# Edges of a two-layer decoder trunk: parameter loads, modulation, tables and the last norm in another order

## The chip, the core and the metric

The kernel runs on one core of a Trainium2 chip. The core has five engines with an instruction stream each: TensorE (PE, with its weight loads as PEld), VectorE (DVE), ScalarE (ACT), GpSimd (POOL) and SyncE (SP), and sixteen DMA engines that serve the queues of all of them. Engines wait for each other on semaphores. The metric is the device time of one execution in microseconds (us); less is better.

## The reference

Two layers over 256 tokens of width 1024, in fp32, then a final RMSNorm. Each layer has a mixer of three head groups and a mixture of 64 experts, and both parts are modulated by a condition `c`:

```python
for l in range(DEPTH):
    mod = c_act @ ada_w[l] + ada_b[l]
    sh_m, sc_m, g_m, sh_f, sc_f, g_f = jnp.split(mod, N_ADA, axis=-1)
    h = modulate(rms_norm(x, norm_mix_w[l]), sh_m, sc_m)
    mix = hybrid_mixer(h, w_in[l], ...)
    x = x + g_m[:, None, :] * mix
    h = modulate(rms_norm(x, norm_ffn_w[l]), sh_f, sc_f)
    ffn = moe_ffn(h, router_w[l], ...)
    x = x + g_f[:, None, :] * ffn
return rms_norm(x, final_norm_w)
```

`modulate(h, shift, scale)` is `h * (1 + scale) + shift`. The mixer projects `h` by `w_in` (1024 by 5648) and splits the columns among Mamba-2 (SSD), HGRN2 and RG-LRU; their outputs are joined and projected by `w_out`. HGRN2 needs, for each pair of positions, the decay `exp(b_t - b_s)` of a running sum `b`. RG-LRU has two gates, `r = sigmoid(.. + ba)` and `i = sigmoid(.. + bx)`, and a recurrence over positions.

## The kernel before

The program is written by hand, engine by engine, with one block for each; the order on an engine is that of its block, and every order between engines is a semaphore. The 256 tokens are two tiles (`TT` = 2) of 128 partitions. Weights stream by SyncE's queue through `ring`, six slots of 1 MB, each refilled when PE has used it; in the expert part a second six slots join.

**Start.** SyncE issues eight loads of 1 MB, the first two thirds of the first modulation weights (`ada_first`, L515), and right behind them the projection weights (`ring`, L521). ScalarE loads `c`, `x` and the constants, norms the two tiles (`rms`, L595 square and L597 root), and then issues the seventeen small loads of layer 0's parameters (`small_params`, L576 to L583, into `prow` and `pall`). PE turns the normed rows (`turn`, L1543), multiplies `c` by the modulation weights in eight units (`ada_unit`, L1512), turns the parameters (`params_turn`, L1527, into bank 5), and brings the modulation's shift and scale into columns (`ada_cols`, L1520). VectorE stands between them: `normed`; `params_now` (L985, L987), which waits for all seventeen loads; the bias add (L1084); `modulation` (L992, L993), which makes the columns `modc`; `modulated` (L978; ScalarE does the other half at L605), which writes `hT`; a memset of `bd`; two casts; and the copy of the turned parameters `pcol` (L1097). PE waits for `modc`, `pcol` and all of `hT` before its first projection (`project`, L1580). GpSimd streams the other modulation weights (`ada_w`) beside the mixer.

**Levels.** HGRN2's decay is done in eight levels. For level i VectorE makes the exponent (`level_in`, L1245, L1246), ScalarE takes the exponential (`decay(i)`, L746), VectorE multiplies queries and keys by it (`level_out`, L1254, L1255), PE multiplies the two (`level(i)`, L1811) and VectorE takes the result by a mask (`take`, L1263). PE's third level is `level(2)`, which needs `decay(2)`. Among these stand RG-LRU's gates on ScalarE: eight sigmoids (L754), which PE waits for before the first output projection (`project_out(0)`, L1823), four tanh (L760) and four exponentials (L763).

**Experts.** Steps of 1, 2 or 4 experts, eight of four in each layer, with gate and up (L1611), down (L1664), and a scatter (L1675) into four accumulator banks. After the last scatter of a layer VectorE gates the sums and adds them to `x` (L1475, L1479).

**Into layer 1** the same functions run as at the start: norms, `modulation`, turns, `modulated`, memset, `pcol`. **At the end** ScalarE squares both tiles (L838) and takes both roots in one instruction (L840), VectorE takes the reciprocal, multiplies both tiles by it (L1486), multiplies both by the norm weights `fnw` (L1490), and SyncE stores both in one DMA (L553). A function that ScalarE's current table does not hold gets an `ACT_TABLE_LOAD` ahead of it.

## Time and profile before

| | |
|---|---|
| runs, median (lowest to highest) | 1763.2 us (1755.47 to 1766.01), 3 runs |
| profiled execution: time, span | 1763.34 us, 1761.5 us |
| busy share of the span | PE 91%, DVE 30%, ACT 21%, POOL 4% |
| mean granted TensorE clock | 0.949 of 2.4 GHz |
| chain that ended last | PE 73%, DMA 14%, DVE 7%, ACT 3%, issue 2% |

The time is the device's; the span is from the first to the last instruction of the same execution. "Idle before, releaser" in a row of the trace, as `[4.66 <-DVE y L1255]`, is how long the engine stood still ahead of the instruction and what ended that. The chain is followed back from the last instruction, at each step to what released it. Line numbers are those of the kernel before.

### The profile page before, as it was taken

How to read it: one execution, taken by the hardware profiler on the slowest of the kernel's cores; microseconds unless marked ns; L12 is line 12 of the kernel's file. 1: busy time of each engine (PE TensorE's matmuls, PEld its weight loads, DVE VectorE, ACT ScalarE, POOL GpSimd, SP SyncE). 2: the span in 40 equal slices, each digit the busy share in tenths (PEclk: the TensorE clock that was granted, in tenths of full speed). 3: DMA queues.
4: the chain of work that ended last, by engine and by line, in shares of the span. 5: the costliest groups of instructions: out<-in, count | busy, mean ns of one | idle time of the engine just before them, and what ended most of it. 6: DMA issues, size and time to landing. Idle time of an engine off the chain costs nothing.

```text
span 1761.5 us, 22315 instructions
## 1 busy us (share of the span) xinstructions
PE 1601.3 (91%) x8046; PEld 933.8 (53%) x8047; DVE 529.2 (30%) x1096; ACT 368.3 (21%) x706; POOL 71.3 (4%) x245
## 2 busy tenths in 40 slices
PE   4999998989989999888979999898998999888984
PEld 2767785454434444443457788655444444344442
DVE  1412167343322222212234213763322222211213
ACT  1124235121111111111121233512111111111111
POOL 0111100000021000000000000000002100000000
PEclk8999999989999999999979999997999999999998
DMA  9876741187999999999967643206699999999994
GB/s 366 290 281 243 261 143 54 38 303 247 400 408 410 391 410 409 409 409 409 405 186 267 200 159 120 82 29 224 233 400 409 409 396 402 409 405 409 409 407 171
DMA packets 177474, 528.87 MB, mean 300 GB/s; under 512 B 18768, under 2 KB 64056, under 8 KB 173264
## 3 DMA queue, kind: packets, MB, share of 16 engines
q1 hardware_dynamic: 163856, 481.47, 72.0%
q0 software_dynamic: 8064, 42.00, 6.1%
q10 hardware_dynamic: 5440, 3.90, 0.7%
q8 instruction: 69, 1.13, 0.3%
q14 instruction: 45, 0.37, 0.1%
HBM read 526.27 MB, written 1.05 MB: 299 GB/s over the span
## 4 chain that ended last, share of the span: by engine, by line
PE 73%; DMA 14%; DVE 7%; ACT 3%; issue 2%; ACTq 0%; SPq 0%; DVEq 0%
PE pb L1611 18%; PE pb L1664 13%; PE pb L1580 10%; PE pb L1675 5%; PE pb L1622 5%; PE pb L1574 5%; PE pb L1823 4%; DMA ring_rest<-in_exp_down 4%; DMA ring_first<-in_exp_down 4%; DMA ring<-in_exp_down 4%; PE pb L1512 2%; PE pb L1596 2%; DMA ada_w<-in_ada_w 1%; PE pb L1834 1%; PE pb L1641 1%
## 5 line engine op out<-in xcount | busy, mean ns | idle before, releaser
L1611 PE MATMUL pb<-ring,xe 128*32 128x512 f32 (+2 forms) x1056 | 251.6, 613 | 13.1 <-DMA ring<-in_exp_up 6.8
L1580 PE MATMUL pb<-hT,ring 128*128 128x256 f32 x1024 | 235.8, 391 | 5.8 <-DVE pcol L1097 5.8
L1580 PEld LDWEIGHTS pb<-hT,ring 128*128 128x128 f32 x1024 | 198.7, 196 | 48.9 <-issue 18.0
L1021 DVE SCALAR_TENSOR_TENSOR h<-sg,wslot,pb 128x256 f32<-128x256 f32 x56 | 26.9, 480 | 439.9 <-ACT sg L609 399.8
L1664 PE MATMUL pb<-ring,hidT 128*64 128x512 f32 (+2 forms) x480 | 134.7, 693 | 25.0 <-DMA ring_first<-in_exp_down 13.4
L1070 DVE TENSOR_TENSOR ylo<-pb,yhi 128x512 fp32r<-128x512 f32 x112 | 77.4, 691 | 244.2 <-ACT yhi L632 244.2
L1611 PEld LDWEIGHTS pb<-ring,xe 128*32 128x32 f32 (+2 forms) x1056 | 76.8, 131 | 120.6 <-issue 120.0
L1611 PE MATMUL pb<-ada_w,xe 128*32 128x512 f32 (+2 forms) x432 | 139.3, 604 | 1.3 <-DMA ring_rest<-in_exp_up 1.3
L1622 PE MATMUL pb<-pick,xthi 128*128 128x256 f32 x480 | 134.2, 314 | 1.9 <-issue 1.7
L1611 PE MATMUL pb<-ring_rest,xe 128*64 128x512 f32 (+2 forms) x448 | 130.9, 596 | 2.2 <-DMA ring<-in_exp_up 2.2
L609 ACT ACTIVATE sg<-pb 128x256 f32<-128x256 f32 x60 | 22.9, 385 | 503.5 <-PE pb L1611 490.4
L632 ACT ACTIVATE yhi<-pb 128x512 fp32r<-128x512 f32 x112 | 66.9, 597 | 257.1 <-PE pb L1664 257.1
L1622 PE MATMUL pb<-pick,xtlo 128*128 128x256 f32 x480 | 117.6, 280 | 0.0
L1622 PEld LDWEIGHTS pb<-pick,xthi 128*128 128x128 f32 x480 | 90.6, 189 | 38.2 <-issue 38.2
L1823 PE MATMUL pb<-ring,yT 128*128 128x512 f32 x224 | 102.4, 611 | 4.3 <-DVE yT L1326 4.3
L1675 PE MATMUL pb<-yhi,put 128*128 128x512 f32 x224 | 99.3, 443 | 1.4 <-DVE ylo L1070 1.4
L1664 PE MATMUL pb<-ring_first,hidT 128*32 128x512 f32 (+2 forms) x144 | 82.4, 727 | 18.1 <-DMA ring_rest<-in_exp_down 17.2
L1664 PE MATMUL pb<-ring_rest,hidT 128*32 128x512 f32 (+2 forms) x320 | 86.4, 702 | 11.5 <-DMA ring<-in_exp_down 10.2
L1622 PEld LDWEIGHTS pb<-pick,xtlo 128*128 128x128 f32 x480 | 90.8, 189 | 4.3 <-issue 4.3
L1574 PE MATMUL pb<-ring,hT 128*128 128x256 f32 (+1 forms) x448 | 92.8, 364 | 0.0
L1675 PE MATMUL pb<-ylo,put 128*128 128x512 f32 x224 | 88.8, 396 | 0.0
L1574 PEld LDWEIGHTS pb<-ring,hT 128*128 128x128 f32 x448 | 80.3, 192 | 11.2 <-issue 1.9
(343 smaller groups left out, 1776.6 us busy)
## 6 DMA issues: line engine op xcount, KB each, us to landing
ring<-in_exp_gate SPq DMA_DIRECT2D x132, 512.0 KB, 13.4
ring<-in_exp_up SPq DMA_DIRECT2D x132, 512.0 KB, 15.4
ring<-in_exp_down SPq DMA_DIRECT2D x60, 1024.0 KB, 16.3
ring<-in_w_in SPq DMA_DIRECT2D x44, 1024.0 KB, 6.0
ada_w<-in_ada_w POOLq DMA_DIRECT2D x40, 1024.0 KB, 7.4
ring_rest<-in_exp_down SPq DMA_DIRECT2D x40, 1024.0 KB, 16.7
ring_rest<-in_exp_gate SPq DMA_DIRECT2D x56, 512.0 KB, 13.8
ring_rest<-in_exp_up SPq DMA_DIRECT2D x56, 512.0 KB, 15.6
```

The costliest lines, as they stand in the source:

```text
L632: A(yhi[:, 512 * half:512 * half + 512], pb[6 + half][:, :], ACT.Copy).then_inc(S["y_hi"], 1)
L1021: V.scalar_tensor_tensor(h[:, 0, :], sg[:, 0, :], wslot[:, :], pb[4][:, DE:2 * DE], ALU.mult, ALU.mult).then_inc(S["h_ready"], 1)
L1070: V.tensor_tensor(ylo[:, c], pb[6 + half][:, :], yhi[:, c].bitcast(fp32), ALU.subtract).then_inc(S["y_lo"], 1)
L1512: ins = M(pb[2][32 * g:32 * g + 32, :], cact[:, kk:kk + 1].broadcast_to([P, 32]), w[:, 512 * g:512 * g + 512], start=k == 0, stop=ada_ends ...
L1574: ins = M(bank[:, n * t:n * t + n], hT[:, k, P * t:P * t + P], ring_unit(u)[:, n * k:n * k + n], start=k == 0, stop=k == KD - 1)
L1580: ins = M(bank[:, T * c:T * c + T], w, hT[:, k, :], start=k == 0, stop=k == KD - 1)
L1596: ins = M(pb[4 + t][:, :], h2T[:, kk, P * t:P * t + P], w[:, :, k, :], start=kk == 0, stop=kk == KD - 1)
L1611: ins = M(pb[4][room * side:room * side + room, :], xe[:, q // 2, kk, at:at + room], w[:, :, k, :], start=kk == 0, stop=kk == KD - 1)
L1622: ins = M(pb[6 + k // 2][:, T * (k % 2):T * (k % 2) + T], part[:, t, d:d + P], pick[:, which, t, :], start=t == 0 and part is xthi, stop=t ...
L1664: ins = M(pb[6 + half][rows, :], hidT[:, 0, P * hc + room * side:P * hc + room * side + room], slots[2 * n + side][:, c:c + 512], start=hc ...
L1675: ins = M(pb[2 * t + half][:, :], put[:, P * t:P * t + P], part[:, 512 * half:512 * half + 512], start=False, stop=last and part is ylo)
L1823: ins = M(pb[2 * t + half][:, :], yT[:, k, chunk(t)], ring_unit(U_OUT + i)[:, c:c + 512], start=i == 0 and k2 == 0, stop=False)
```

## The change

Nothing is computed otherwise, except that the last norm multiplies in one instruction what it did in two. What moves:

- ScalarE issues the parameter loads of layer 0 ahead of the norms.
- SyncE waits, behind the eight modulation loads, until the sixth has landed, before it issues projection weights.
- At the start VectorE's bias add goes ahead of `params_now`, and PE's `ada_cols` ahead of `params_turn`.
- In both layers `pcol` is copied ahead of the memset and the casts, and PE no longer waits for it before the first projection.
- `decay(2)` goes ahead of the sigmoids, in both layers.
- Behind the last eviction of each layer ScalarE takes a root of `eps` into `ss[:, 3:4]`, which nobody reads, so that the table load stands there.
- `modulation` of layer 1 goes ahead of the last gating.
- The last norm and the store go tile by tile, with a fused multiplication.

ScalarE at the levels of layer 0, before (L746 is the exponential of a level, L754 the sigmoids, L760 the tanh, L763 the exponentials of the gates):

```order
L746 ACT_TABLE_LOAD
L746 ACTIVATE xh<-xh 128x1024
L754 ACT_TABLE_LOAD
L754 ACTIVATE xbcT<-pb,pcol 128x256 x8
L746 ACT_TABLE_LOAD
L746 ACTIVATE xh<-xh 128x1024
L760 ACTIVATE xbcT<-xbcT,lruc 128x256 x4
L746 ACTIVATE xh<-xh 128x1024
L763 ACTIVATE hT<-xbcT,lruc 128x256 x4
```

And with the change, its lines numbered anew (L748, L757, L762, L765 are the same four):

```order
L748 ACT_TABLE_LOAD
L748 ACTIVATE xh<-xh 128x1024 x2
L757 ACT_TABLE_LOAD
L757 ACTIVATE xbcT<-pb,pcol 128x256 x8
L762 ACTIVATE xbcT<-xbcT,lruc 128x256 x4
L748 ACT_TABLE_LOAD
L748 ACTIVATE xh<-xh 128x1024
L765 ACTIVATE hT<-xbcT,lruc 128x256 x4
```

The second level's exponential now follows the first, and the tanh follow the sigmoids without a table load between them.

VectorE at the start of layer 0, before (L985 and L987 are `params_now`, L1084 the bias add, L1091 the memset):

```order
L972 TENSOR_SCALAR z<-x,rstd 128x1024
L985 COPY prow_now<-prow 116x128
L987 COPY pnow<-pall 128x128
L1084 TENSOR_TENSOR ada_mix<-pb,ada_bias 128x512
L992 COPY modc<-pb 128x8
L993 SCALAR_TENSOR_TENSOR modc<-pb,pnow 128x8
L978 TENSOR_SCALAR hT<-pb,modc 128x256 x4
L1091 MEMSET bd 128x1024
```

And with the change:

```order
L975 TENSOR_SCALAR z<-x,rstd 128x1024
L1086 TENSOR_TENSOR ada_mix<-pb,ada_bias 128x512
L988 COPY prow_now<-prow 116x128
L990 COPY pnow<-pall 128x128
L995 COPY modc<-pb 128x8
L996 SCALAR_TENSOR_TENSOR modc<-pb,pnow 128x8
L981 TENSOR_SCALAR hT<-pb,modc 128x256 x4
L1094 COPY pcol<-pb 128x116
L1095 MEMSET bd 128x1024
```

The bias add stands ahead of the two parameter copies, and the parameter columns ahead of the memset.

ScalarE from the last eviction of layer 1 to the end, before:

```order
L632 ACTIVATE yhi<-pb 128x512
L835 DMA fnw<-in_final_norm_w 128x1024
L838 ACTIVATE xo,ss<-x 128x1024 x2
L840 ACT_TABLE_LOAD
L840 ACTIVATE ss<-ss,eps 128x2
L199 UNCONDITIONAL_BRANCH
```

And with the change:

```order
L635 ACTIVATE yhi<-pb 128x512
L836 ACT_TABLE_LOAD
L836 ACTIVATE ss<-eps 128x1
L838 DMA fnw<-in_final_norm_w 128x1024
L841 ACTIVATE xo,ss<-x 128x1024
L843 ACTIVATE ss<-ss,eps 128x1
L841 ACTIVATE xo,ss<-x 128x1024
L843 ACTIVATE ss<-ss,eps 128x1
```

The table load with a root of `eps` stands ahead of the norm weights' load, and each square is followed by its own root.

The diff:

```diff
--- before.py
+++ after.py
@@ -513,6 +513,8 @@
             ada_l0 = a["ada_w"][0].rearrange("(p k) c -> p k c", p=P)
             for k in range(KD):
                 sp.dma_start(ada_first[:, k, :], ada_l0[:, k, 0:2 * D]).then_inc(first_in[k // 2], 16)
+            sp.wait_ge(first_in[KD // 2 - 2], 32)
+            sp.sem_inc(slots_taken, 1)
 
             for l in range(L):
                 for i, c in enumerate(W_COLS):
@@ -549,9 +551,10 @@
                 visits(sp, visit_count(sp), quad_loads)
                 sp.wait_ge(S["acc_done"], 2)
                 sp.sem_inc(slots_taken, 1)
-            sp.wait_ge(final, TT + 6)
-            sp.dma_start(out.rearrange("b (t p) d -> p (b t) d", p=P), xo[:, :, :]).then_inc(out_sem, 16)
-            sp.wait_ge(out_sem, 16)
+            for t in range(TT):
+                sp.wait_ge(x_done, 4 * L + 4 + t + 1)
+                sp.dma_start(out.rearrange("b (t p) d -> p (b t) d", p=P)[:, t, :], xo[:, t, :]).then_inc(out_sem, 16)
+            sp.wait_ge(out_sem, 16 * TT)
 
 
         @block.scalar
@@ -645,13 +648,12 @@
                     if ada_ends(u):
                         ada_copy(u)
 
+            small_params(0)
             for l in range(L):
                 act.wait_ge(mix_clear, l + 1)
                 for t in range(TT):
                     act.wait_ge(x_done, 4 * l + 2 * t + 2)
                     rms(t, sqj, S["ss_mix"])
-                if l == 0:
-                    small_params(0)
                 modulated(0, hT, turn_banks, S["h_chunks"], S["hT_ready"])
                 if l == 0:
                     act.wait_ge(params_in, 16 * 17)
@@ -748,12 +750,12 @@
                 for k in range(2):
                     from_unit(W_LG + k, lru_g[:, 2 * k:2 * k + 2, :], ACT.Gelu_apprx_tanh).then_inc(S["w_act"], 1)
                 decay(1)
+                decay(2)
                 act.wait_ge(S["gate_mm"], 1)
                 for k, dst, r in ((0, lru_r, R_BA), (1, lru_i, R_BX)):
                     for j in range(LRU_J):
                         A(dst[:, j, :], pb[2 * k + j // 2][:, T * (j % 2):T * (j % 2) + T], ACT.Sigmoid,
                           bias=pcol[:, r + j:r + j + 1]).then_inc(S["gate_sig"], 1)
-                decay(2)
                 act.wait_ge(S["gate_sig"], 8)
                 act.wait_ge(S["lruc_ready"], 1)
                 for j in range(LRU_J):
@@ -831,13 +833,14 @@
                     pair_step(j, j % 4)
                 visits(act, n, visit_pairs)
                 sums_hi(N_STEPS - 1 + 2 * n)
+                A(ss[:, 3:4], eps[:, :], ACT.Sqrt)
 
             act.dma_start(fnw[:, :], a["final_norm_w"].partition_broadcast(P)).then_inc(const_in, 16)
             for t in range(TT):
                 act.wait_ge(x_done, 4 * L + 2 * t + 2)
                 A(xo[:, t, :], x[:, t, :], ACT.Square, accum_out=ss[:, t:t + 1]).then_inc(final, 1)
-            act.wait_ge(final, TT)
-            A(ss[:, 2:4], ss[:, 0:2], ACT.Sqrt, scale=1.0 / D, bias=eps[:, :]).then_inc(final, 1)
+                act.wait_ge(final, 2 * t + 1)
+                A(ss[:, 2 + t:3 + t], ss[:, t:t + 1], ACT.Sqrt, scale=1.0 / D, bias=eps[:, :]).then_inc(final, 1)
 
 
         @block.gpsimd
@@ -1078,23 +1081,22 @@
                 if l == 0:
                     for t in range(TT):
                         normed(t, xn, S["ss_mix"], S["xn_ready"])
-                    params_now(0)
                     dve.wait_ge(bias_in[0], 16)
                     dve.wait_ge(ada_used, ADA_START)
                     V.tensor_tensor(ada_mix[:, 0, :], pb[2][:, :], ada_bias[:, 0, :], ALU.add).then_inc(ada_rows, 1)
+                    params_now(0)
                     modulation(0, pb[4])
                 else:
-                    modulation(0, pb[4])
                     for t in range(TT):
                         normed(t, xn, S["ss_mix"], S["xn_ready"])
                 modulated(0, hT, turn_banks, S["h_chunks"], S["hT_ready"])
+                dve.wait_ge(S["params_turned"], 1)
+                own(V.tensor_copy(pcol[:, :], pb[5][:, 0:R_END]), S["pcol"], 1)
                 V.memset(bd[:, :, :, :], 0.0).then_inc(S["bd_zero"], 1)
                 if l == 0:
                     dve.wait_ge(const_in, 16)
                     V.tensor_copy(identr[:, :], ident[:, :]).then_inc(parts_made, 1)
                     V.tensor_copy(negr[:, :], neg[:, :]).then_inc(parts_made, 1)
-                dve.wait_ge(S["params_turned"], 1)
-                own(V.tensor_copy(pcol[:, :], pb[5][:, 0:R_END]), S["pcol"], 1)
 
                 lb = pcol[:, R_LB:R_LB + L * HG_H].rearrange("p (l h) -> p l h", l=L)
                 link(V.tensor_copy(lbt[:, 0, :], lb[:, 0, :]))
@@ -1468,6 +1470,7 @@
                 if l + 1 < L:
                     dve.wait_ge(mix_clear, l + 2)
                     params_now(l + 1)
+                    modulation(0, pb[4])
                 for t in range(TT):
                     dve.wait_ge(S["acc_done"], t + 1)
                     for half in range(2):
@@ -1479,15 +1482,11 @@
                         V.tensor_tensor(x[:, t, cols], x[:, t, cols], gated[:, i, :], ALU.add).then_inc(x_done, 1)
                 dve.wait_ge(x_done, 4 * l + 8)
 
-            dve.wait_ge(final, TT + 1)
-            V.reciprocal(rstd[:, :], ss[:, 2:4]).then_inc(final, 1)
-            dve.wait_ge(final, TT + 2)
-            for t in range(TT):
-                V.tensor_scalar(xo[:, t, :], x[:, t, :], rstd[:, t:t + 1], None, ALU.mult).then_inc(final, 1)
-            dve.wait_ge(final, TT + 4)
             dve.wait_ge(const_in, 32)
             for t in range(TT):
-                V.tensor_tensor(xo[:, t, :], xo[:, t, :], fnw[:, :], ALU.mult).then_inc(final, 1)
+                dve.wait_ge(final, 2 * t + 2)
+                link(V.reciprocal(rstd[:, t:t + 1], ss[:, 2 + t:3 + t]))
+                V.scalar_tensor_tensor(xo[:, t, :], x[:, t, :], rstd[:, t:t + 1], fnw[:, :], ALU.mult, ALU.mult).then_inc(x_done, 1)
 
 
         @block.tensor
@@ -1687,13 +1686,12 @@
                     pe.wait_ge(silu_c, 1)
                     for u in range(ADA_START):
                         ada_unit(u)
-                    params_turn()
                     pe.wait_ge(ada_rows, 1)
                     ada_cols(ada_mix, pb[4])
+                    params_turn()
                 else:
                     turn(xn, turn_banks, S["xn_ready"], S["h_chunks"])
                 pe.wait_ge(S["modc"], 2)
-                pe.wait_ge(S["pcol"], 1)
                 pe.wait_ge(S["hT_ready"], KD)
                 for i in range(W_HQ + 2):
                     project(l, i)
```

## Rows read from the trace of the kernel before

**Rows 1.** Chain of work, 0 to 110 us: start us, us, what.

```profile
1.23 12.09 DMA x<-in_x
...
23.83 8.11 DMA pall<-in_router_bias
...
32.36 0.70 DVE ada_mix L1084
...
33.11 2.11 PE pb L1520 x32
...
35.52 1.90 DVE hT L978 x4
...
38.99 9.99 PE pb L1580 x32
...
49.97 7.10 PE pb L1580 x32
```

**Rows 2.** Timeline, 0 to 110 us: start us, us, engine, line, operation.

```profile
17.32 0.34 ACTq L576 DMA_DIRECT2D prow<-in_ssd_conv_w  x1
...
27.60 1.92 PE L1512 MATMUL pb<-ada_first,cact 128*32 128x512 f32 x16 [1.27 <-DMA ada_first<-in_ada_w]
```

**Rows 3.** DMA of 18 to 20, of 24 to 26, and of 17 to 32 us.

```profile
DMA packets 121, 0.86 MB, mean 430 GB/s; under 512 B 16, under 2 KB 16, under 8 KB 16
...
DMA packets 171, 0.80 MB, mean 399 GB/s; under 512 B 54, under 2 KB 75, under 8 KB 75
...
q10 hardware_dynamic: 1064, 0.13, 6.2%
```

**Rows 4.** Timeline, 264 to 279 us, levels 1 to 3 of layer 0.

```profile
264.69 0.69 DVE L1246 TENSOR_TENSOR xh<-xdec 128x512 f32<-128x512 f32 x1
...
266.58 3.03 ACT L754 ACTIVATE xbcT<-pb,pcol 128x256 f32<-128x256 f32 x8
...
266.65 2.05 PE L1811 MATMUL pb<-xdt,y 128*128 128x128 f32 x16 [0.89 <-DVE y L1255]
...
268.34 0.68 DVE L1246 TENSOR_TENSOR xh<-xdec 128x512 f32<-128x512 f32 x1
...
272.01 0.69 DVE L1254 TENSOR_TENSOR xdt<-qkg,xh 128x512 f32<-128x512 f32 x1 [2.99 <-ACT xh L746]
...
273.36 3.68 PE L1811 MATMUL pb<-xdt,y 128*128 128x128 f32 x16 [4.66 <-DVE y L1255]
...
278.33 1.20 DVE L1273 SCALAR_TENSOR_TENSOR hT<-hT,xbcT 128x1024 f32<-128x1024 f32 x1
```

**Rows 5.** Windows, 273 to 277 us: busy by engine, granted clock, DMA.

```profile
273.00:277.00 4.00, 3.64 (x17) 3.64 (x18) 3.94 (x7) 3.97 (x8) 0.00 (x0) 0.57 0.00 0
```

**Rows 6.** Timeline, third level of layer 1.

```profile
1122.91 3.40 PE L1811 MATMUL pb<-xdt,y 128*128 128x128 f32 x16 [4.66 <-DVE y L1255]
```

**Rows 7.** Timeline, 900 to 908 us, into layer 1.

```profile
900.83 0.17 DVE L992 COPY modc<-pb 128x8 f32<-128x8 f32 x1
...
901.35 0.16 DVE L971 RECIPROCAL rstd<-ss 128x1 f32<-128x1 f32 x1 [0.28 <-ACT ss L597]
...
905.34 1.93 ACT L605 ACTIVATE hT<-pb,modc 128x256 f32<-128x256 f32 x4 [2.73 <-PE pb L1543]
...
908.06 4.21 PE L1580 MATMUL pb<-hT,ring 128*128 128x256 f32 x10 [1.97 <-DVE pcol L1097]
```

**Rows 8.** Timeline, 1751 to 1757 us, the end.

```profile
1751.37 1.28 ACT L840 ACT_TABLE_LOAD   x1
...
1753.26 1.42 DVE L1486 TENSOR_SCALAR xo<-x,rstd 128x1024 f32<-128x1024 f32 x2
...
1757.10 0.39 SPq L553 DMA_DIRECT2D out<-xo  x1
```

**Rows 9.** The norm weights' tile: its load and time to landing.

```profile
L835 ACTq DMA_DIRECT2D fnw<-in_final_norm_w x1: 338/338/338, 1742.7 to 1742.7; - x1
...
DMA to landing us min/median/max: 4.1/4.1/4.1
```

## The prediction, made before the result was known

> **What bounds the kernel now.** I read the page first: TensorE is busy for 91% of the span and the chain that ended last is 73% PE and 14% DMA (table above), so the time is that of one long chain, and an edit counts only where the chain leaves PE. Then I read the chain of work in order of time, for the five places that the change touches: the start, the decay levels of each layer, the passage to layer 1, and the end. In each the reader is to see which wait ends last, and then, in the timeline, what is late next.
>
> At the start the last wait is for the seventeen small parameter loads: the last is issued at 23.83 and lands 8.11 us later, at 31.94 [rows 1]. The first of them is issued at 17.32, behind the two norms on ScalarE, while PE is through with the modulation weights at 27.60 + 1.92 = 29.52 [rows 2]. Everything up to the first projection at 38.99 hangs on that landing [rows 1]. In the decay levels PE stands 4.66 us before the third attention level and VectorE 2.99 us for ScalarE's exponential [rows 4]; layer 1 has the same 4.66 [rows 6]. Between the levels and the experts PE works on what the previous step hands it, so a piece saved there moves all behind it. The expert steps later wait for loads of weights, but those loads are issued when a slot or a list of experts is ready, which are moved too.
>
> **The start.** Seventeen issues move from behind the norms to ahead of them. They took 23.83 + 0.46 - 17.32 = 7.0 us [rows 1, 2]; x, which the norms wait for, lands at 1.23 + 12.09 = 13.3 [rows 1], so issues that begin by 6.3 are covered; they begin when the silu of c is done, whose load is the first on that queue. If they ran 0.5 us over, the norms would be late by that, and PE waits 1.27 us for the last modulation weights anyway [rows 2]. What they cost is DMA time. Of 18 to 20 us, with 16 packets under 2 KB, the core moved 430 GB/s; of 24 to 26, with 75, 399 [rows 3]. That is 7% of 2 us, 0.14 us, for 59 small packets. ACT's queue carries 1,064 packets between 17 and 32 us [rows 3], so all of them cost about 2.6 us of transfer, of which some 0.6 already falls ahead of the last modulation weights. Between no further delay and 2.0 us I take 0.7, because the loads queue behind x and the constants, are free to run from about 16.5, and in the row of 24 to 26 get fewer packets than the large queue does, which lets through about 300 more by 27 us (300 x 0.14/59 = 0.7).
>
> The Trainium skill (DMA: Bandwidth & Descriptors, Queues, rings and completion order) says that each DMA engine goes round robin between the queues that have work, a packet at a time. The row of 24 to 26 agrees in kind, and by that rule the parameters are neither starved nor served first, which speaks against the change as far as it delays the weights. The term above stays that of the rows.
>
> SyncE's new wait holds the projection loads until the sixth modulation slice has landed, two slices of 1 MB, some 5 us, before the last one. Queued behind it on SyncE are only those loads, which could not overtake anyway; the first is needed at the first projection, and one unit of 1 MB takes about 2.6 us at 400 GB/s, so it is there near 31. Cost nothing; without that cover each us beyond 35 would be lost one to one.
>
> So the weights are consumed at 29.5 + 0.7 = 30.2. Then the bias add 0.70, the columns 2.11, the two copies of 0.15 with their gaps 0.30, the modulation 1.90 [rows 1], and four gaps of 0.03: 35.4. The parameter copies run under the columns, if the loads land by 32.5 (I expect 29 to 30). The memset, the casts and the parameter columns (37.42 to 38.99) no longer stand ahead of PE; they lie beside the first projection, which runs for 9.99 us [rows 1]. Gain 38.99 - 35.4 = **3.6 us**, between 2.3 (all 2.0 of delay) and 4.3.
>
> **The decay levels, twice.** ScalarE starts the sigmoids at 266.58 behind a table load of 1.28, so it is through with level 1's exponential at 265.3; VectorE has level 2's input ready at 264.69 + 0.69 = 265.38 [rows 4]. The exponential that is moved ahead waits 0.1 and ends near 266.5. The eight sigmoids start 1.2 us later and end at about 270.9; PE, which waits for them before the next output projection, is there only later (below). Their tanh follows without another table. VectorE then stops nowhere: level 3's input ends at 268.34 + 0.68 = 269.02 [rows 4], the two products take 1.2 and end at 270.2 instead of 273.3. PE starts at 270.3 instead of 273.36, 3.1 us earlier. The sixteen matmuls that follow take 3.68, against 2.05 for the same sixteen a level before [rows 4]; the granted clock of 273 to 277 is 0.57 [rows 5], nearly the lower of its two levels (1.2 of 2.4 GHz), and PE had stood still for 4.66 us. With 1.6 us of standstill I expect the full level: another 1.6. After that PE reaches the output projection at 272.3, 1.4 us after the sigmoids. Late next are level 3's exponential (0.2 to 0.3 us later than now, since it follows a table load and the tanh) and the recurrence's weight; both have the 7 us of an output projection as cover. Gain **4.7 us** per layer, 3.1 if the clock falls all the same. Layer 1 shows 3.40 for the third level behind the same idle time [rows 6], so the same 4.7.
>
> **Into layer 1.** VectorE is through with x at 900.8 and spends 900.83 to 901.1 on the modulation columns; then it waits 0.28 for the root and takes the reciprocal at 901.35 [rows 7]. The columns move to where VectorE waits for PE's last scatter, and the root's table load, 1.28 as at the end [rows 8], moves to where ScalarE waits for x. So the reciprocal comes at 900.83: 0.5 us. From there the rows of x, PE's turns and the modulation are a chain; ScalarE's part ends last, at 905.34 + 1.93 = 907.27, and PE starts at 908.06, since it waits for the parameter columns behind the memset [rows 7]. Without that wait it starts at 907.3 - 0.5 = 906.8. Gain **1.3 us**; 0.5 if something else holds PE.
>
> **The end.** The table load of 1.28 at 1751.37 goes. The root of the second tile is taken there, and from the root's start to the first product takes 1753.26 - 1752.65 = 0.6 [rows 8]. The fused multiplication has no row of its own; the same operation on 1,024 columns takes 1.20 [rows 4]. So the second tile is done at 1751.37 + 0.6 + 1.2 = 1753.2, the first 1.5 us earlier, and the last store is issued at 1753.2 instead of 1757.10 [rows 8]. The store takes 4.4 us to the end of the span now; I leave it so, though half the bytes may take up to 0.7 less. The norm weights' load is issued 1.6 us later than at 1742.7 and lands 4.1 after its issue [rows 9], at 1748.4, ahead of the last root and of the first product. Gain **3.9 us**, 3.7 to 4.6.
>
> The Trainium skill (ScalarE: Activation LUTs, What ACT_TABLE_LOAD costs) puts a switch of tables at 1.28 us for the load and another 1.38 for a drain. By it this term would be 5.3, the sum 1.4 larger. The row shows the root beginning right behind the load, with no drain, so I count 1.28.
>
> **Sum.** 3.6 + 4.7 + 1.3 + 4.7 + 3.9 = 18.2 us. The profiled execution took 1763.34 us, as good as the median of the runs, 1763.2. 1763.3 - 18.2 = **1745.1 us**, 1.03% less. 1% is 17.6 us, and about what a measurement of this kernel can tell from no change.
>
> **Rivals.**
> - The clock falls at the third level in both layers in spite of the shorter wait. For it: PE also has short gaps around there. Against: behind a gap of 0.89 the sixteen matmuls run in 2.05 [rows 4]. It gives 1745.1 + 3.2 = 1748.3.
> - The first projection is granted the full clock. Its 32 matmuls take 9.99, a later one's 7.10 [rows 1]; PE stands still 3.8 us before it, and would for 2.3. Against it: ahead of that stand only the tiny column matmuls. 1745.1 - 2.9 = 1742.2.
> - The expert steps give back half of the 14.3 us won ahead of them, because their loads meet each other differently. For it: one program's runs already differ by 10 us. Against: the loads begin on events that move with PE. 1752.3.
> - Slower than before, by one mechanism: the clock in the expert steps. Each wait for expert weights there is long enough for the lower level, and where it reaches into the next stretch as at 273.36 it costs 1.6 us more [rows 4]. It needs more than eleven further such stretches to eat 18.2 us; with the sixteen steps of four experts in both layers, all caught, it is 25.6 - 18.2 = 7.4 us slower, 1770.7. Nothing in the trace says that an earlier start favours this.
>
> **How the numbers follow.** Forecast 0.60, clock at the level 0.13, clock at the start 0.11, half given back 0.13, slower 0.03. The bounds of the terms give 12.7 to 19.5 us, 22.4 with the start's clock; the range reaches to the third rival on one side: 1739.5 to 1753. The forecast lies so near the 1% line (1745.6) that its chance is split: faster 0.52, within 1% 0.45, slower 0.03.
>
> **What would show it.** The first projection at 35 to 36, behind the modulation and no longer the parameter columns; the parameters landed by 30.5; the last modulation slice at 28.3 and not 27.6. PE's wait before the third level 1.6 and its matmuls 2.05, twice; no DVE wait for ScalarE there. The distance from the last scatter to the first projection of layer 1 shorter by 1.3. No table load behind the last square, and the span ending 4.4 us behind the last store's issue. I am wrong if the modulation weights land after 30, if PE waits for the sigmoids, or if the five places are earlier but the expert steps longer.

## The result and the profile after

The changed kernel took 1732.6 us by median (1730.9 to 1740.1, 4 runs), the kernel before beside it 1760.6; the ratio is 0.986, 95% interval 0.984 to 0.988. That is outside the range forecast (1739.5 to 1753), below it. The direction was right, and the chain is shorter in each of the five places; the amount was not. The profiled execution took 1732.43 us with a span of 1730.6.

First the chain of work of the kernel after, from 4 to 45 us (start us, us, what), which answers to [rows 1]:

```profile
4.50 23.21 DMA ada_first<-in_ada_w
...
27.75 1.97 PE pb L1511 x16
...
29.81 0.70 DVE ada_mix L1086
...
30.56 2.11 PE pb L1519 x32
...
33.03 0.34 ACT hT L608
...
35.06 8.71 PE pb L1579 x32
```

The last wait is now for the modulation weights, whose last slice lands at 27.7, against 27.6 in [rows 2]. The first projection starts at 35.06 and takes 8.71 where it took 9.99. The parameters' landing shows in VectorE's copy, which waited for it (timeline, 22 to 34 us):

```profile
31.59 0.23 DVE L988 COPY prow_now<-prow 116x128 f32<-116x128 f32 x1 [1.09 <-DMA pall<-in_router_bias]
```

The copy starts at 31.59, in the kernel before at 31.97: only 0.4 us earlier, although the loads were issued about 11 us earlier. Of 18 to 20 us the queues show why:

```profile
DMA packets 223, 0.79 MB, mean 397 GB/s; under 512 B 100, under 2 KB 128, under 8 KB 128
...
q1 hardware_dynamic: 111, 0.78, 96.9%
q10 hardware_dynamic: 112, 0.02, 5.1%
```

q1 is SyncE's, q10 ScalarE's (packets, MB, share). Here they move packet for packet, so that many small packets wait behind as many large ones; of 24 to 26 us it is 117 and 115. In the kernel before, whose small loads were issued from 17.3 to 23.8 us, q1 had 103 packets and q10 68 of 24 to 26 us.

The levels of layer 0, timeline, 262 to 273 us, against [rows 4]:

```profile
264.00 2.05 PE L1809 MATMUL pb<-xdt,y 128*128 128x128 f32 x16 [1.58 <-DVE y L1257]
...
265.88 7.03 PE L1821 MATMUL pb<-ring,yT 128*128 128x512 f32 x16
266.29 1.28 ACT L748 ACT_TABLE_LOAD   x1
267.58 1.06 ACT L748 ACTIVATE xh<-xh 128x1024 f32<-128x1024 f32 x1
...
268.67 0.69 DVE L1256 TENSOR_TENSOR xdt<-qkg,xh 128x512 f32<-128x512 f32 x1 [2.29 <-ACT xh L748]
```

PE waits 1.58 us and not 4.66, and its matmuls run in 2.05; layer 1 has the same two numbers. VectorE now waits 2.29 us for the fourth level's exponential instead, under an output projection of 7.03, where it costs nothing. The granted clock behind the wait, 0.57 in [rows 5], is 1.00 (windows: us, busy of PE, PEld, DVE, ACT, POOL, clock, DMA share, GB/s):

```profile
264.00:268.00 4.00, 4.00 (x21) 2.84 (x22) 2.37 (x4) 3.94 (x8) 0.00 (x0) 1.00 0.02 4
```

The end, timeline from 1716 us, against [rows 8, 9]:

```profile
1716.21 0.34 ACTq L838 DMA_DIRECT2D fnw<-in_final_norm_w  x1
1716.82 1.28 ACT L836 ACT_TABLE_LOAD   x1
...
1718.11 0.20 ACT L836 ACTIVATE ss<-eps 128x1 f32<-128x1 f32 x1
...
1720.15 0.39 PE L1674 MATMUL pb<-ylo,put 128*128 128x512 f32 x1
...
1724.79 1.29 DVE L1489 SCALAR_TENSOR_TENSOR xo<-x,rstd,fnw 128x1024 f32<-128x1024 f32 x1
...
1725.77 0.29 ACT L843 ACTIVATE ss<-ss,eps 128x1 f32<-128x1 f32 x1
...
1726.10 1.86 SPq L556 DMA_DIRECT2D out<-xo  x2
1726.29 1.28 DVE L1489 SCALAR_TENSOR_TENSOR xo<-x,rstd,fnw 128x1024 f32<-128x1024 f32 x1
```

The row of 1720.15 is PE's last scatter. The kernel before has it here:

```profile
1745.77 0.40 PE L1675 MATMUL pb<-ylo,put 128*128 128x512 f32 x1
```

From there to the end of the span it is 1730.6 - 1720.15 = 10.45 us, against 1761.5 - 1745.77 = 15.73 before: 5.3 us. It is 10.45 to 10.52 in all nine profiles with the new end and 15.69 to 15.77 in all nine with the old one. The second store is issued when its product ends, at 1727.6, 3.0 us ahead of the end and not 4.4.

### The profile page after: what moved, and what is told of

Read it like the earlier page. It is cut to its first block, busy times and chain, and to the rows that moved or that the text cites. A ratio compares the mean times of both kernels' runs of the same rounds, so it can differ in the third digit from the quotient of the medians.

```text
span 1730.6 us, 22319 instructions
## 1 busy us (share of the span) xinstructions
PE 1583.6 (92%) x8046; PEld 926.0 (54%) x8047; DVE 528.2 (31%) x1095; ACT 369.6 (21%) x709; POOL 71.5 (4%) x245
## 4 chain that ended last, share of the span: by engine, by line
PE 74%; DMA 14%; DVE 8%; issue 2%; ACT 1%; SPq 0%; ACTq 0%; DVEq 0%
PE pb L1610 18%; PE pb L1663 13%; PE pb L1579 11%; PE pb L1573 5%; PE pb L1674 5%; PE pb L1621 5%; DMA ring_rest<-in_exp_down 4%; PE pb L1821 4%; DMA ring<-in_exp_down 4%; DMA ring_first<-in_exp_down 4%; PE pb L1511 2%; PE pb L1595 2%; DMA ada_first<-in_ada_w 1%; PE pb L1640 1%; PE pb L1832 1%
## 5 line engine op out<-in xcount | busy, mean ns | idle before, releaser
L1663 PE MATMUL pb<-ring,hidT 128*64 128x512 f32 (+2 forms) x480 | 130.5, 662 | 26.6 <-DMA ring_first<-in_exp_down 15.4
L1821 PE MATMUL pb<-ring,yT 128*128 128x512 f32 x224 | 98.6, 593 | 4.3 <-DVE yT L1328 4.3
L1663 PE MATMUL pb<-ring_rest,hidT 128*32 128x512 f32 (+2 forms) x320 | 82.5, 675 | 10.4 <-DMA ring<-in_exp_down 9.1
```

The source lines that it names most:

```text
L1663: ins = M(pb[6 + half][rows, :], hidT[:, 0, P * hc + room * side:P * hc + room * side + room], slots[2 * n + side][:, c:c + 512], start=hc ...
L1821: ins = M(pb[2 * t + half][:, :], yT[:, k, chunk(t)], ring_unit(U_OUT + i)[:, c:c + 512], start=i == 0 and k2 == 0, stop=False)
```

## The experiments

**The levels alone, and everything but the levels.**

```diff
                 decay(1)
+                decay(2)
                 act.wait_ge(S["gate_mm"], 1)
...
-                decay(2)
```

> The kernel before with one edit, the exponential of level 2 ahead of the sigmoids in both layers. By the waits alone it is 9.4 us faster (3.1 of standstill and 1.6 of matmuls at the lower clock, twice), 1751 on a median of 1760.6, and the last output projections behind VectorE's norm (8.83 and 8.77 us in the kernel before, 7.13 and 7.08 in the changed one, layer 0) may come out at either pair. If the surplus of the change over its direct terms (about 10 us) belonged to this edit, it would be 17 us or more faster, and both pairs would be the short ones.

> The changed kernel with level 2's exponential back behind the sigmoids. By the direct terms it loses 9.4 us of the measured 28, and is 18 to 19 us faster than before, if the surplus is the granted clock and stays. If the surplus hangs on the levels it is 9 us faster than before, the sum of the other terms.

Measured: the levels alone 1746.9 us, ratio 0.992 (0.9903 to 0.9938), so 12.5 us; the rest 1747.8, 0.9933 (0.991 to 0.9957), 11.6 us. Their sum is 24, and both are above the terms forecast, 9.4 and 8.8. In the profile of the levels alone PE waits 1.6 us and its matmuls take 2.05, as forecast. What is above the terms stands behind them: from the third level to the eighth (last) output projection it is 74.75 and 74.77 us in its two layers, 78.1 to 78.4 in the kernel before (table below), of which the sixteen matmuls explain 1.6 and 1.4. With the two waits, 3.1 each, this profile gives 12.9 us for the edit. The seventh and eighth are PE's last two output projections of a layer; each takes 7.1 or 8.8 us, and in this profile the seventh is short in both layers.

**The start.** One run has everything of the start, one only the order on VectorE and TensorE, without the early loads and SyncE's wait.

```diff
 # both
-                    params_now(0)
                     dve.wait_ge(bias_in[0], 16)
                     dve.wait_ge(ada_used, ADA_START)
                     V.tensor_tensor(ada_mix[:, 0, :], ...)
+                    params_now(0)
...
-                pe.wait_ge(S["pcol"], 1)
 # start_only alone
+            small_params(0)
...
+            sp.wait_ge(first_in[KD // 2 - 2], 32)
```

> The kernel before with the start's edits: parameter loads first, SyncE's wait, modulation columns ahead, parameter columns ahead of the memset in both layers and no wait of PE for them. By the direct terms 3.9 us at the start and 0.8 into layer 1, 4.7 together. The first projection starts near 35.1. If its shorter first projection (8.71 for 9.99) comes with the shorter wait, 1.3 more, 6.0.

> As start_only, but the parameter loads stay behind the norms and SyncE does not wait. The changed kernel's loads landed at 31.57, only 0.4 ahead of before, and the columns end at 32.7; so the order alone should give the same start, near 35.1, and the same time as start_only within 0.4 us. If the early loads matter, the first projection starts 1 us or more later than in start_only.

Measured: 1750.4 us, 0.9957 (0.9938 to 0.9975), and 1754.3, 0.997 (0.9952 to 0.9987). But the first projection starts at 34.94 and at 34.97. Order alone gives all of the 4.1 us by which it starts earlier (39.15 by mean in the kernel before); the early loads give nothing there. With them the copy of the parameters starts at 31.17, without at 32.16; the modulation waits for the column matmuls until 32.6 in any case. The intervals, 4.4 to 10.9 us and 2.3 to 8.4, both hold the 4.8 us that the traces give: the 4.1, and 0.7 into layer 1, where PE no longer waits for `pcol`. The two times differ by 3.9 us, where 0.4 was expected; the intervals overlap, and the next pair does not repeat it.

**The early loads, taken out of the changed kernel, with and without SyncE's wait.**

> The changed kernel with the parameter loads behind the norms and without SyncE's wait, as before. With the order of VectorE and TensorE changed, the first projection began at 34.97 without the early loads and at 35.06 with them. Theory that the early loads give nothing: within 1 us of the changed kernel, whose two timings gave 1732.6 and 1738.0, so 1733 to 1738, with the first projection at 35.0 +- 0.1 and the parameters landed at 32.1. Rival, that they do carry time (the first projection's clock, 8.7 against 9.7 at the granted clock, since the loads no longer disturb): 1.0 to 1.5 us later than the changed kernel, and the first projection at 9.6 to 9.8.

> The changed kernel without SyncE's wait behind the eighth modulation load, the parameter loads early as in the change. Theory that the early parameter loads alone set the first projection's clock, through the turn of the parameters that comes 0.5 us earlier: first projection 8.6 to 8.8 as in the changed kernel. Rival, that SyncE's wait does, since the projection loads then meet the others later: 9.6 to 9.7. The time is within 1 us of the changed kernel by either.

Measured: without early loads and wait 1736.5 us (1731.2 to 1741.8), first projection at 35.06 for 9.62; without the wait alone 1735.2 (1728.5 to 1737.4), at 35.37 for 8.57. Neither is told apart from the changed kernel, 1737.5 over all its runs (below). The duration seemed to follow the early loads (8.6 to 9.2 with, 9.6 to 9.7 without) until two further profiles with them had 9.46 and 9.65: the loads are not shown to set it. SyncE's wait does not set it either, since without that wait it took 8.57. In its first 2.8 us the projection runs at a granted clock of 0.50, as it did before the change.

**The clock behind a wait.** Two kernels add matmuls to the kernel before, whose results nobody reads, inside a wait of PE, and move nothing else; a third does it to the changed kernel, with one more matmul at the start, which the lines below leave out.

```diff
 # level_filled
+                    if i == 2:
+                        for k in range(4):
+                            M(pb[4 + k % 2][:, :], ident[:, :], qkg[...], start=True, stop=True)
                     if i:
                         pe.wait_ge(S["lev_ready"], 2 * i)
 # before_filled, after_filled
+                for half in range(2):
+                    M(pb[6 + half][:, :], sel2[...], ada_ffn[:, 1, :], start=True, stop=True)
                 ada_gates(ada_ffn, pb[6:8])
                 pe.wait_ge(S["yT_ready"], 9)
                 project_out(6)
```

> The kernel before with two more 128x512 matmuls in each layer, a repeat of the ones that spread the gates, in the 2.1 us in which PE waits for the last y before the seventh output projection; the output is the same. They take 1.8 us at full clock and so lie inside the wait. Clock theory: with the wait filled the seventh and eighth output projections run at 7.13 and 7.08 in both layers, where the profile before has 8.83 and 8.78 in both; it gives 3.4 us per layer that would have been caught, 3 to 7 us by the median: 1753 to 1756. Rival, that the clock there is set by something else than that wait (the work on other engines, or chance): 8.83 and 8.78 in one or two of the layers in spite of it, and the time same as before, 1759.4, or 0.4 later where the matmuls overrun.

> The changed kernel with the same two extra matmuls in each layer, and one more 128x512 matmul at the start, behind the parameter turn, while PE waits 2 us for hT; the output is the same. Clock theory: the first projection takes less than 8.7 (down to 7.1 if the one matmul is enough), the seventh and eighth output projections 7.13 and 7.08 in both layers: 1729 to 1731.5 against 1732.6, so little, since the first profile has only one of the four still at the lower level. If the extra matmul at the start runs at the lower level it takes 1.8 us and still ends ahead of hT. Rival, no effect of the clock: 1732.6, or up to 1 later.

> The kernel before with four more 128x512 matmuls in each layer, in PE's wait of 4.66 us before the third level; the output is the same. They take 3.5 us at the full clock. The wait itself stays, so the third level begins where it began. Clock theory: the third level's sixteen matmuls take 2.05 in both layers instead of 3.4 to 3.8, and the output projection behind them 7.03 in both (elsewhere up to 8.3): 1.4 to 1.7 us per layer, up to 3 with the projection, so 1753.5 to 1756.5. Rival, that the shorter matmuls need the exponential to be earlier (their inputs, not the clock): 3.4 to 3.8 still, and 1759.4.

Measured: 1752.9 us, 0.9973 (0.996 to 0.9986), 6.4 us faster, for the filled wait ahead of the seventh output projection; 1754.4, 0.9974 (0.9957 to 0.9991), 4.0 us faster, for the filled level. Timeline of PE in level_filled:

```profile
266.77 3.60 PE L1808 MATMUL pb<-qkg,consts 128*128 128x512 f32 x8
271.54 2.05 PE L1814 MATMUL pb<-xdt,y 128*128 128x128 f32 x16 [1.17 <-DVE y L1255]
```

and the same place in the kernel before, profiled again:

```profile
273.06 3.78 PE L1811 MATMUL pb<-xdt,y 128*128 128x128 f32 x16 [4.65 <-DVE y L1255]
```

The distance from the second level to the third is 6.63 us against 6.70, so the inputs come hardly earlier; PE has something to do while it waits, the granted clock behind it is 1.00 where [rows 5] has 0.57, and the matmuls take 2.05 in both layers. So the long matmuls of [rows 4] were the clock. The seventh output projection, behind a wait of its own, shows both durations. Here it is in the changed kernel's third profile, in before_filled and in level_filled:

```profile
332.22 8.83 PE L1821 MATMUL pb<-ring,yT 128*128 128x512 f32 x16 [2.13 <-DVE yT L1328]
```

```profile
339.62 7.13 PE L1823 MATMUL pb<-ring,yT 128*128 128x512 f32 x16 [0.41 <-DVE yT L1326]
```

```profile
337.21 7.13 PE L1826 MATMUL pb<-ring,yT 128*128 128x512 f32 x16 [2.13 <-DVE yT L1326]
```

In its first 4 us the granted clock is 0.64 where it takes 8.83, as in the changed kernel's third profile, and 1.00 where it takes 7.13, as in the last kernel below (windows):

```profile
332.20:336.20 4.00, 3.98 (x6) 1.71 (x7) 0.00 (x0) 0.00 (x0) 0.00 (x0) 0.64 0.17 71
```

```profile
330.80:334.80 4.00, 4.00 (x12) 1.85 (x11) 0.31 (x3) 0.00 (x0) 0.00 (x0) 1.00 0.26 103
```

It takes 8.83 in 12 of 16 layers profiled with the long wait at the level, in 3 of 12 with the short one, in none of 4 with this wait filled, and 7.13 in both layers of level_filled. So the stretch is caught more often behind a long wait at the level, 60 us earlier. These are counts from 17 profiles, in which the layers of one profile need not be independent: they point to the level's wait and do not prove it, and the mechanism is open.

The changed kernel with the seventh's wait filled, and one matmul more at the start, is not told apart from the changed kernel: 1734.8 (1731.4 to 1738.6). The seventh is 7.13 in both layers there, but the eighth, behind 2.1 us of tiny column matmuls, 8.83 in both, and the first projection 9.14: one matmul more at the start was not enough.

**The end alone, and the way into layer 1 alone.**

```diff
 # end_only: the three parts of the end as in the change, and
+                if l == L - 1:
+                    A(ss[:, 3:4], eps[:, :], ACT.Sqrt)
 # passage_only
+                if l + 1 < L:
+                    A(ss[:, 3:4], eps[:, :], ACT.Sqrt)
...
                     params_now(l + 1)
+                    modulation(0, pb[4])
...
+                if l == 0:
+                    pe.wait_ge(S["pcol"], 1)
-                pe.wait_ge(S["pcol"], 1)
```

> The kernel before with the end alone changed: the root of eps behind the last eviction of layer 1, the last norm and the store by tile, the fused multiplication. The trace comparison puts this term at 4.4 to 4.5 us against 3.9 forecast. Theory that the five terms add up: the last store's end lies 4.4 us less behind the last scatter than before, and the time is 1755.0 (ratio 0.9975). Rival, that the end hides more (a further wait that went with it): 1751 to 1753.

> The kernel before with the way into layer 1 alone changed: the modulation of layer 1 ahead of the last gating, the root of eps behind layer 0's last eviction, and in layer 1 the parameter columns ahead of the memset with no wait of PE for them. The trace comparison has it at 1.0 where the forecast said 1.3. Theory that the terms add up: 1758.2 (ratio 0.9993), and the distance from layer 0's last scatter to layer 1's first projection shorter by 1.0 to 1.3. Rival, that it carries a part of the surplus (the first projection of layer 1 at a higher clock): 1755 to 1756.

Measured: 1751.5 us, 0.9962 (0.9944 to 0.9979), and 1755.2, 0.9974 (0.9957 to 0.999): 7.9 and 3.2 us, above the 5.3 and 1.2 that the traces give. The 1.2 is the distance from the last addition to `x` in layer 0 to the first projection of layer 1: 7.27 us in the kernel before, 6.07 with the way changed alone and 6.06 in the changed kernel. The intervals, 3.7 to 9.9 us and 1.8 to 7.6, hold the first and not the second. Both times lie where the rivals had them, but the profiles show neither rival's mechanism: no further wait went with the end, which is 10.5 us behind the last scatter as in the changed kernel.

**How far one program differs from itself.** Both kernels unchanged, twice more each.

> The changed kernel once more, unchanged. What is asked: how much of the 26.8 us is the program and how much is the granted clock of one execution. Clock theory: the surplus over the five terms (8 to 9 us) is TensorE's clock in the stretches behind its waits, so within the program the time follows the mean granted clock of each run, and the profiled execution may show the last two output projections of a layer at 8.83 and 8.78 where the first profile had 7.13 and 7.08, each such pair worth 3.4 us. Time 1733 +- 3 by median. Rival, that the surplus is in the program (fixed terms larger than forecast): the same durations at the same places as in the first profile, within 0.1 us, and runs that differ by no more than 2 us.

> The kernel before once more, unchanged, compared with itself. Each part timed so far came out about 3 us faster than its own terms: the levels 12.5 against 9.4, the start 9.0 against 4.7, the end 7.9 against 4.4, the filled wait 6.5 against 3.4. Theory that the surplus is the granted clock, which each edit changes in stretches behind waits: 1759.4 +- 1, ratio 0.9995 to 1.0005, its interval holding 1. Rival, that the comparison favours whatever is compared by some 3 us: 1756.5, ratio 0.998. Of its profile: the third level of a layer takes 3.4 to 3.8, the seventh and eighth output projections 7.1 or 8.8 by chance.

> The changed kernel a third time. With the terms as the traces now have them (start 4.1, first projections 0.7, levels 6.2 twice, passage 1.0, end 4.6: 22.8) against a kernel before of 1758.9: 1736.1, ratio 0.987. Theory that the first timing (1732.6, four runs) was low by chance: 1735 to 1738. Rival, that it was right and the second high: 1732 to 1734.

> The kernel before a third time, compared with itself; the second gave 1756.0 and ratio 0.9982 with an interval that just leaves 1 out. Theory that this was chance: ratio 0.999 to 1.001. Rival, that whatever is compared comes out some 2 us faster than the runs it is compared with: 0.998 again.

Measured: the changed kernel 1738.0 (1735.5 to 1739.0) and 1738.2 (1732.1 to 1740.6); the kernel before 1756.0 and 1757.9, 0.9982 (0.9966 to 0.9997) and 0.9985 (0.9967 to 1.0004) of the runs of itself that it was compared with. So a program compared with itself came out 2 us faster twice; why is open, and a single part's surplus of that size proves nothing. All 14 runs of the changed kernel have a median of 1737.5, the 92 runs of the kernel before that stood beside others 1759.3: 21.7 us, 1.2%. With the 24 runs in which it was timed against itself it is 1758.9 and 21.4. The stretches of one profile each, between starts of PE's matmuls, in us:

| stretch | before, three profiles | after, three profiles | mean gain |
|---|---|---|---|
| to the first projection | 38.99, 39.25, 39.21 | 35.06, 35.05, 35.06 | 4.1 |
| to the second level, layer 0 | 227.66, 227.11, 226.41 | 225.31, 226.07, 227.87 | 0.6 |
| to the third level | 6.71, 6.70, 6.71 | 3.63, 3.63, 3.63 | 3.1 |
| to the eighth output projection | 78.07, 78.42, 78.08 | 74.74, 76.44, 76.44 | 2.3 |
| to the second level, layer 1 | 764.77, 765.22, 768.34 | 760.87, 761.55, 761.38 | 4.8 |
| to the third level | 6.71, 6.71, 6.71 | 3.62, 3.63, 3.63 | 3.1 |
| to the eighth output projection | 78.08, 78.07, 78.08 | 74.74, 74.76, 74.76 | 3.3 |
| to the end | 560.51, 559.92, 560.56 | 552.63, 555.37, 555.23 | 5.9 |

The stretch of 227 us is not shown to be shorter: its values before and after overlap. The two longest stretches hold the expert steps. Across all seven profiles with the way into layer 1 as before, the first of them runs from 760.9 to 768.3, so of its 4.8 us only the 1.2 of the passage is shown; of the last 5.9 the 5.3 of the end. With those two, the column sums to 4.1 + 0.6 + 5.4 + 1.2 + 6.4 + 5.3 = 23.0 us, 22.4 without the 0.6, against 21.7 by the medians. The three profiled executions of each kernel lie 27.3 us apart, since those of the kernel before were slower than its median.

**A version that beats both.** The column matmuls between the last two output projections go into the wait ahead of them, into another bank, and each projection waits only for the rows of y it uses. VectorE signals that bank as read.

```diff
-                pe.wait_ge(S["yT_ready"], 9)
+                pe.wait_ge(S["pcol"], 2)
+                ada_cols(ada_ffn, pb[4])
+                pe.wait_ge(S["yT_ready"], 7)
                 project_out(6)
-                ada_cols(ada_ffn, pb[5])
+                pe.wait_ge(S["yT_ready"], 9)
                 project_last(7)
```

> The changed kernel with the 32 column matmuls of the second modulation (2.02 us) moved from between the seventh and the eighth output projection into the 2.13 us in which PE waits ahead of the seventh, for both layers, into another bank, and with the seventh waiting for the two rows of y that it uses instead of all four. Theory that this place is a chain of PE: the seventh begins 0.0 to 0.1 us earlier, the eighth directly behind it, 2.0 us earlier than now in each layer: 4.0 to 4.2 us, 1732.5 where the changed kernel has 1736.5 by both timings, and 7.13 and 7.08 for the two, since no stretch of small matmuls stands between them. Rival, that the small matmuls do not count as work for the clock: 8.83 for the seventh in both layers behind them, which takes 1.7 per layer back: 1736. Rival, that a later wait takes the gain (the next norm's): the router's matmuls begin where they did.

Measured: 1729.3 us (1726.8 to 1730.8), ratio 0.982 (0.9795 to 0.9845), 9.0 less than the changed kernel beside it and 8.3 less than its 14 runs. Timeline of PE:

```profile
328.74 2.09 PE L1519 MATMUL pb<-consts,ada_ffn 128*64 128x2 f32 x32
330.76 7.13 PE L1821 MATMUL pb<-ring,yT 128*128 128x512 f32 x16
337.73 7.03 PE L1832 MATMUL pb<-ring,yT 128*128 128x512 f32 x16
```

Both layers read so. From the end of the sixth projection to the router's matmuls it is 27.2 us in layer 0, and 29.6 in the changed kernel's first profile, where both projections were short too: the moved matmuls give 2.4 us per layer there, 2.0 expected, and no later wait takes them back. The rest is the clock, for the eighth projection takes 8.83 in five of the six layers of the changed kernel's three profiles and 7.03 in both here. The rival that tiny matmuls ahead of the seventh bring the lower level in both layers did not come true: it runs in 7.13 in both. That is one profile, and the seventh was short in four of those six layers anyway.

## Why the prediction was wrong

The forecast was 12.5 us too high. That divides in three: a wrong base, terms of the sum that were too small, and a measurement that fell low by luck. Without the luck the changed kernel, at 1737.5, still lies below the range forecast.

1. **The base, 4.0 us.** The sum was made against 1763.3, the profiled execution and the median of three runs. The later runs have 1759.3. The three profiled executions of the kernel before took 1763.3, 1763.2 and 1765.9, all above that, so that two numbers that seemed to confirm each other did not. This was a step of "the sum"; with the right base the forecast would have been 1741.1.
2. **Terms sized too low, 3.5 us (21.7 by the medians against 18.2).** The levels were put at 4.7 each and gave 5.4 and 6.4 in the table. The wait itself gave 3.08 (6.71 to 3.63), as forecast. The clock of the sixteen matmuls, put at 1.6 twice, gave 1.6 in layer 0 and 1.4 in layer 1; the 3.40 of [rows 6] allowed no more there, so "the same 4.7" was misread. Put at nothing, without a reason, was what the clock costs further on: in the output projection next to the level, which took 7.03 to 7.36 in the kernel before (8.34 in end_only) and 7.03 behind the short wait, and in the seventh, 1.7 us when it is caught, in six of six layers before and two of six after. The end was put at 3.9 and gave 5.3: the store was left at 4.4 us, and that of one tile ends 3.0 us after its issue. The start was put at 3.6 and gave 4.1. The way into layer 1 was put at 1.3 and gave 1.2.
3. **The timing of four runs, 4.9 us.** This is luck: it fell at 1732.6, where the same program has 1737.5 over 14 runs. Its profile has the highest clock of the changed kernel's three: 0.963, against 0.956 twice.

By its own steps:

- **The delay of the modulation weights** (0.7) was 0.15 at most: they are consumed from 27.75, and the kernel before has 27.60, 27.66 and 27.75 in its three profiles. The reasoning from packets took too much; the small loads got half of the packets and almost none of the bytes.
- **The parameters landed by 30.5** did not come true: the copy that waits for them starts at 31.59. It cost nothing, since the columns run until 32.67. At the 112 packets that q10 moved in 2 us, the 1,064 packets of [rows 3] take about 19 us, an estimate, and the forecast did not make that sum. By the Trainium skill (DMA: Bandwidth & Descriptors, Queues, rings and completion order) the engines go round robin by packets; the 111 against 112 packets agree.
- **SyncE's wait costs nothing**: held as far as the runs can tell; without it the changed kernel takes 1735.2 against 1737.5.
- **The first projection at 35 to 36, behind the modulation**: held, 35.06. It was put down to issues moved and order changed; the order alone gives it.
- **The third level**: 1.6 and 2.05, held twice. "No wait of VectorE there" held for the third level; the 2.29 us for the next exponential were named as next in line, and hidden.
- **Into layer 1**: 1.2 us, with VectorE and the root as forecast and no table load ahead of the root.
- **The end**: no table load behind the last square, but the span ends 3.0 us behind the last store's issue and not 4.4. The norm weights' load was to be issued 1.6 us later, behind the new root; it is issued at 1716.21, ahead of that table load. The row of the root follows its table load at once, as before; the 1.4 us of drain that the Trainium skill (ScalarE: Activation LUTs, What ACT_TABLE_LOAD costs) adds do not show here: 1716.82 + 1.28 = 1718.10, and the root starts at 1718.11.
- **The rival of a full clock at the first projection** (2.9 us) came true in part: 8.7 us, then 8.7 and 9.5. **Half given back in the experts** did not: that stretch became no longer. **Slower by the clock there** did not either. The clock was treated as a danger to single stretches; behind the levels it gave 2.3 and 3.3 us, where the forecast had 1.6 each.

What stays open: why a program compared with itself is 2 us faster, and why the wait at the level reaches the seventh output projection. Whether the expert stretches gained anything is not shown either: of the 4.8 us in the first of them, 1.2 are the passage and 0.6 the eighth projection, which was short in one of three; the other 3.0 have no cause here.

## What to carry to other kernels

A removed wait of several us on TensorE is worth its length and the slow matmuls behind it, and what it does to later stretches should be counted at each stretch that stands at 8.8 in one layer and 7.1 in another. When single runs spread by 10 us and the forecast is for 18, make the sum against many runs rather than the profiled execution. Measure a term from the events that it lies between, in more than one profile: taken from the norm weights' issue in one profile, the end would be 4.4 us and not 5.3. Where an engine waits, look for small work that stands between its large pieces and can be moved into the wait: here that gave 8 us for a few moved lines.

## What the runs showed of the hardware

In the changed kernel two DMA queues moved 97 to 117 packets each in every 2 us from 16 to 26, at 395 to 416 GB/s in all, though one moved 0.75 to 0.83 MB in that time and the other 0.01 to 0.04. Loads issued 11 us earlier landed 0.4 us earlier. Behind waits of 4.7 and of 2.1 us on TensorE the granted clock of the next 4 us was 0.57 and 0.64 in the windows shown, close to the lower level of 1.2 GHz. By the durations it was so behind the first wait each time (3.24 to 3.78 us for the sixteen matmuls in 18 of 18 layers) and behind the second in 15 of 30 (the seventh output projection). Behind 1.6 us the sixteen matmuls took 2.05 in all 16 layers profiled so. The seventh output projection took 7.13 or 8.83 in every profile, nothing in between.
